# A hybrid decoder step on one core: prompt attention by head pairs, and cache loads into finished query and key tiles

## What was changed

Three parts.

**Prompt attention by pairs.** A step now handles both heads of a pair: 16 steps. PE alternates between the halves: the scores of head 0 use rows 0 to 63 of the array and those of head 1 rows 64 to 127, into different banks; the value products alternate between the two halves of the output rows. DVE scales head 0's weights, and ACT now scales head 1's (L2544 of the changed kernel); ACT copies two of three turned banks, DVE one. There are six weight buffers (three pairs) instead of three, and one buffer for turned weights instead of two.

**Cache loads during prompt attention.** `q2` and `k2` are stored pair by pair, so that the memory of pair 0 is finished early. The loads of the first three slots wait only for the scores of steps 7, 11 and 15; the fourth waits for the last output copy. The copies that make `qd`, and the product `bn` with its mask, move ahead of prompt attention (`v_own_samples`); the `qzs` copies stay behind it.

**FFN.** The high and low parts of the first six tiles of `act` are made during the last two units, three in each; then the other 16 follow as before.

```diff
@@ plan_swa @@
-            for n in range(SH * 4 + 2):
+            item("bn")
+            for n in range(SH * 2 + 2):
                 if n >= 2:
-                    item("ap", n - 2, 0)
-                    item("ap", n - 2, 1)
+                    for i in range(3):
+                        item("ap", n - 2, i)
...
@@ a_ffn, v_ffn @@
+                if final:
+                    for k in range(MR * u, MR * u + MR):
+                        v_act_low(k)
...
-            for k in range(FT):
-                L.need("a_hi", FT * l + k + 1)
-                L.did(nc.vector.tensor_tensor(alo[:, k], act[:, k], ahi(l, k).bitcast(F32), ALU.subtract), "a_lo")
-                if k == 5:
+            for k in range(2 * MR, FT):
+                v_act_low(k)
+                if k == 2 * MR:
                     v_split(L, l, (0, 0, 1))
...
-        q2 = W_.take(NG * 4 * T, "p (g f t) -> p g f t", g=NG, f=4)
-        k2 = W_.take(NG * 4 * T, "p (g f t) -> p g f t", g=NG, f=4)
+        qk = W_.take(2 * NG * 4 * T, "p (f i g t) -> p f i g t", f=4, i=2, g=NG)
+        q2, k2 = [qk[:, :, i].rearrange("p f g t -> p g f t") for i in range(2)]
...
@@ pe_attn @@
+                    for i in range(12):
+                        if i % 4 == 0:
+                            b = fill(pe, ("ap", m, i // 4))
+                        if i % 6 == 0:
+                            pe.wait_ge(S(("ap_first", "ap_second")[i // 6]), m + 1)
+                        ins = t.transpose(b[:, P * (i % 4):P * (i % 4) + P],
+                                          sc2[:, 2 * (m % 3) + i // 6, P * (i % 6):P * (i % 6) + P], ident[:])
...
+                    b = [fill(pe, ("as", n, e, 0)) for e in range(2)]
+                    for e, q in enumerate(rows_):
+                        filled(("as", n, e, 0), t.matmul(b[e][:, :], q2[q, 0, f, P * r:P * r + P], k2[q, 0, f, 0:SEQ],
+                                                         start=True, stop=True))
...
+                    for c in range(6):
+                        for e, q in enumerate(rows_):
+                            hc = slice(SD * (2 * f + e), SD * (2 * f + e) + SD)
+                            vv = Vt[:, c, 0, hc] if c < 4 else Vt[:, r, c - 3, hc]
+                            ins = t.matmul(b[q, 0:P], vv, pT2[:, P * (6 * e + c):P * (6 * e + c) + P], start=(c == 0),
+                                           stop=(c == 5), skip_group_check=True)
...
@@ a_attn @@
+                if 1 <= n <= NA:
+                    x = 16 * ((n - 1) % 3)
+                    i = 2 * ((n - 1) % 3) + 1
+                    L.need("a_inverse", n)
+                    L.did(s.activation(sc2[:, i], sc2[:, i], ACT.Copy, scale=sa[:, x + 11:x + 12]), "ap_second")
...
@@ sp_swacache @@
-                if n == 0:
-                    for i in range(2):
-                        landed(sp, ("ap", NA - 1, i))
+                if n < 3:
+                    for e in range(2):
+                        landed(sp, ("as", 4 * n + 7, e, 1))
+                    if n == 0:
+                        landed(sp, ("bn",))
+                elif n == 3:
                     landed(sp, ("ao", NA - 1))
-                    landed(sp, ("bn",))
-                    sp.wait_ge(S("qzs_ready"), 1)
                     sp.wait_ge(S("v_stored"), 32 * 6)
```

More of the change, by code:

```diff
@@ L2407, in a_first_h @@
                 a_square(L, "fo0", 2, m)
[L2411 to L2414 removed]
+        NA = SH * 2
         def pe_attn(pe):
@@ L2421, in pe_attn @@
                     landed(pe, ("qkv", u, i))
+            pe.wait_ge(S("qd_ready"), 1)
+            b = fill(pe, ("bn",))
+            for s in range(2):
+                for g in range(NG):
+                    for f in range(4):
+                        ins = t.matmul(b[32 * f:32 * f + 32, 96 * s + 32 * g:96 * s + 32 * g + 32],
+                                       qd[g][:, f, 4 * s:4 * s + 4, :].rearrange("p b n -> p (b n)"), k2[:, g, f, SEQ:],
+                                       start=(s == 0 and g == 0), stop=(s == 1 and g == 2), skip_group_check=True)
@@ L2422, in pe_attn @@
+            filled(("bn",), ins)
+            rows_ = [slice(64 * e, 64 * e + 64) for e in range(2)]
             for n in range(NA + 2):
+                m = n - 2
                 if n >= 2:
[L2424 to L2433, removed]
-                if n < NA:
[L2435 to L2440, removed]
-                    for g in (1, 2):
-                        ins = t.matmul(b[:, P * (g - 1):P * g], q2[q, g, f, P * r:P * r + P],
-                                       k2[q, g, f, P * r:P * r + P], start=True, stop=True)
-                    filled(("as", n, 1), ins)
+                    for i in range(12):
[5 more added lines that the diff above has]
+                                          sc2[:, 2 * (m % 3) + i // 6, P * (i % 6):P * (i % 6) + P], ident[:])
+                        if i % 4 == 3:
+                            filled(("ap", m, i // 4), ins)
@@ L2445, in pe_attn @@
                 if n >= 2:
-                    f, r, e = step(m)
-                    landed(pe, ("ap", m, 0))
-                    landed(pe, ("ap", m, 1))
+                    f, r = m // 4, m % 4
+                    for i in range(3):
+                        landed(pe, ("ap", m, i))
                     b = fill(pe, ("ao", m))
-                    hc = slice(SD * (2 * f + e), SD * (2 * f + e) + SD)
                     for c in range(6):
-                        vv = Vt[:, c, 0, hc] if c < 4 else Vt[:, r, c - 3, hc]
-                        ins = t.matmul(b[64 * e:64 * e + 64, 0:P], vv, pT2[:, m % 2, P * c:P * c + P],
-                                       start=(c == 0), stop=(c == 5))
@@ L2679, in v_sattn @@
                       "qzs_ready" if g == NG - 1 else None)
-            b = full(L, ("bn",))
-            for s in range(2):
-                ins = v.tensor_tensor(sx[:, s, 7 * P:], b[:, 96 * s:96 * s + 96], MN[:, s].rearrange("p g n -> p (g n)"),
-                                      ALU.add)
-                if s:
-                    free(L, ("bn",), ins)
-                else:
-                    L.did(ins)
             def masked(s):
@@ L2745, in a_sattn @@
             s_ = nc.scalar
-            landed(L.e, ("as", NA - 1, 0))
-            landed(L.e, ("as", NA - 1, 1))
+            L.need("v_stored", 32 * 6)
+            for e in range(2):
+                for i in range(2):
+                    landed(L.e, ("as", NA - 1, e, i))
             def weights(s):
```

132 lines of the change are left out of this document (75 added, 57 removed).

## The computation

```python
SWA_GROUPS = ((128, 1), (512, 4), (2048, 16))     # window, dilation
SWA_HEADS, SWA_HEAD_DIM = 8, 64
for g, (win, dil) in enumerate(SWA_GROUPS):
    k_all = kg if past_k is None else concatenate([past_k[g], kg])
    o, lse = dilated_group_attn(q[:, :, g], k_all, v_all, off, dil, win // dil + 1)
w = softmax(stack(lses), axis=0)
o = einsum('gblh,gblhd->blhd', w, stack(outs))     # merge of the three groups
y = o.reshape(bt, L, SWA_WIDTH) @ w_o

def swiglu(h, w_in, w_out):
    gu = h @ w_in
    return (silu(gu[..., :D_FF]) * gu[..., D_FF:]) @ w_out
```

## The kernel as it stood

| | |
|---|---|
| median of 3 runs | 2214.02 us (2211.15 to 2217.9) |
| profiled execution | 2214.46 us, of which the span is 2212.7 us |
| busy share of the span: PE, DVE, ACT, POOL | 89%, 48%, 32%, 7% |
| mean granted clock of TensorE | 0.941 of full speed |
| prompt attention, first score reduction to last output copy | 1290.86 to 1421.04 us |
| sample attention, from there to the first pass of the output projection | 1421.04 to 1549.03 us |

### Profiler output for the unedited kernel

How to read it: one execution, slowest core, us unless ns; L and a number is a source line. 1 busy time by engine, 2 the same in 40 slices (tenths; PEclk the granted TensorE clock), 3 DMA queues, 4 the chain that set the end, 5 groups by cost and what they waited for, 6 DMA issues and landing times.

```text
span 2212.7 us, 35064 instructions
## 1 busy us (share of the span) xinstructions
PE 1961.1 (89%) x14822; PEld 1780.5 (80%) x14822; DVE 1060.1 (48%) x1819; ACT 697.5 (32%) x1179; POOL 160.9 (7%) x205
## 2 busy tenths in 40 slices
PE   5657799977999999999999999677888799999998
PEld 4556688854999999998998977552775599999998
DVE  6669623454443334326887147631465253333422
ACT  4323214332343333224443234230333243332311
POOL 1135100001000000002000100131000000000000
PEclk9778899998999999999999989898999799999999
DMA  5533414517233322221223210196423433233131
GB/s 147 146 67 47 76 59 152 171 39 257 67 86 86 95 76 90 86 72 55 63 77 110 94 40 1 49 286 199 133 77 116 164 83 95 76 94 97 64 97 49
DMA packets 219528, 218.01 MB, mean 99 GB/s; under 512 B 16964, under 2 KB 202768, under 8 KB 217360
## 3 DMA queue, kind: packets, MB, share of 16 engines
q1 hardware_dynamic: 201296, 142.61, 22.7%
q0 software_dynamic: 17120, 70.13, 9.7%
q10 hardware_dynamic: 992, 3.54, 0.5%
HBM read 200.23 MB, written 11.83 MB: 96 GB/s over the span
## 4 chain that ended last, share of the span: by engine, by line
PE 62%; DVE 6%; DMA 5%; ACT 1%; POOL 1%; issue 1%; DVEq 0%; POOLq 0%; ACTq 0%; SPq 0%
PE ps L1522 47%; PE ps L2271 3%; PE ps L2453 2%; DMA arena<-in_cache_swa_k_dram 2%; DMA arena<-in_cache_swa_v_dram 2%; PE ps L2438 2%; DVE arena L593 1%; PE ps L1310 1%; DMA arena<-in_cache_mem_v_dram 1%; PE ps L2428 1%; DVE ring_r L2190 1%; PE ps L2260 1%; PE ps L2641 1%; PE ps L1816 1%; PE ps L2442 1%
## 5 line engine op out<-in xcount | busy, mean ns | idle before, releaser
L1522 PE MATMUL ps<-h_ffn_r,w_parts_r 128*128 128x272 f32 x3328 | 557.3, 288 | 1.5 <-DVE w_parts_r L1515 1.5
L1522 PEld LDWEIGHTS ps<-h_ffn_r,w_parts_r 128*128 128x128 f32 x3328 | 469.8, 189 | 2.1 <-DVE w_parts_r L1515 1.9
L1522 PE MATMUL ps<-h_lo_r,w_parts_r 128*128 128x272 f32 x1920 | 379.3, 288 | 0.0
L1522 PEld LDWEIGHTS ps<-h_lo_r,w_parts_r 128*128 128x128 f32 x1920 | 294.8, 188 | 0.0
L1509 ACT ACTIVATE w_parts_r<-ring 128x2048 fp32r<-128x2048 f32 (+1 forms) x76 | 128.5, 1691 | 344.9 <-PE ps L1522 344.8
L1515 DVE TENSOR_TENSOR w_parts_r<-ring,w_parts_r 128x2048 fp32r<-128x2048 f32 (+1 forms) x76 | 152.8, 2011 | 119.9 <-ACT w_parts_r L1509 119.0
L1619 DVE TENSOR_TENSOR arena<-ps,rstd 128x272 f32<-128x272 f32 (+1 forms) x176 | 69.2, 436 | 294.0 <-PE ps L1522 294.0
L571 DVE TENSOR_TENSOR arena<-arena 128x32 f32<-128x32 f32 (+7 forms) x238 | 135.6, 579 | 24.6 <-ACT arena L1895 17.2
L1522 PE MATMUL ps<-act_lo_r,w_parts_r 128*128 128x272 f32 x704 | 146.3, 289 | 0.0
L593 DVE RECIPROCAL arena<-arena 128x544 f32<-128x544 f32 (+4 forms) x43 | 115.8, 2694 | 16.0 <-ACT arena L1885 7.6
L1522 PEld LDWEIGHTS ps<-act_lo_r,w_parts_r 128*128 128x128 f32 x704 | 111.6, 190 | 0.0
(11 more groups left out here) (395 smaller groups left out, 3391.0 us busy)
## 6 DMA issues: line engine op xcount, KB each, us to landing
ring<-in_ffn_w_in_dram SPq DMA_DIRECT2D x88, 512.0 KB, 5.0
ring<-in_ffn_w_out_dram SPq DMA_DIRECT2D x16, 1408.0 KB, 6.2
ring<-in_attn_w_qkv_dram SPq DMA_DIRECT2D x18, 1024.0 KB, 5.1
ring<-in_mem_w_kv_dram SPq DMA_DIRECT2D x16, 1024.0 KB, 6.0
arena<-in_cache_mem_k_dram POOLq DMA_DIRECT2D x16, 1024.0 KB, 6.4
arena<-in_cache_mem_v_dram POOLq DMA_DIRECT2D x16, 1024.0 KB, 6.7
ring<-in_mem_w_q_dram SPq DMA_DIRECT2D x8, 1024.0 KB, 6.7
ring<-in_mem_w_o_dram SPq DMA_DIRECT2D x8, 1024.0 KB, 9.5
```

Source lines behind the costliest of these rows:

```text
L1522: last = [t.matmul(outs[h], wp[:, k, cs], x[:, half(h)], start=start and n == 0, stop=stop and n == 2) for h in range(2)]
```

## Timing with the edit

Faster: a run takes 3.4% less time than it did.

| | before | changed |
|---|---|---|
| median, us | 2212.59 (2208.36 to 2217.9, 4 runs) | 2137.31 (2136.03 to 2139.01, 4 runs) |
| ratio | 1 | 0.9659, 95% interval 0.9636 to 0.9682 |
| profiled execution, us (span) | 2214.46 (2212.7) | 2136.03 (2134.2) |
| first reduction to last output copy | 130.2 | 90.8 |
| last output copy to the output projection | 128.0 | 97.8 |

What follows compares the result with a forecast made beforehand. It took prompt attention to be bound by TensorE and the next stage by loads, with a TensorE wait in each FFN. Savings of 29.4 + 28.9 + 8.0 = 66.3 us from 2214.5 gave 2148.2, range 2134 to 2172.

Steps and rivals of the forecast that it cites:

- the pair step: Prompt attention: DVE's work of 4.39 us plus an Exp wait of 1.09 sets each step at 5.5 us.
- the 5 us for the lower clock: Start of prompt attention: TensorE at the lower clock takes 9.1 us a step, adding between 0 and 7, taken as 5.
- the end: Prompt attention's finish: last pair's reductions and Exp, 3.97 us, then inverse, copies, transposes and value products, 7.95.
- the half rate behind the FFN's wait: FFN: work behind the wait for the low part partly runs at the lower clock; its removal saves 1.7 us.
- Cache loads: Sample attention: three of 16 loads moved into prompt attention, last output copy to projection 99.1 us against 128.0, 28.9 less.
- a further early load: Sample attention: TensorE reaches the last keys at about E + 36 too, so one more early load would not help.
- Start and FFN: Start of prompt attention: first wide scores at the lower clock, 1.4 us; FFN: waits and half rate gone, 8.0 us less.
- the eighth part: FFN: the eighth low part stands behind a weight piece's split on both engines and may come 0.5 us late.
- A: Prompt attention: the array's halves don't overlap, TensorE sets the pair step at 7.5 us; 32 more, 2180. Chance 0.10.
- B: Prompt attention: the clock stays at the lower level throughout, TensorE's 9.1 us sets the step; 53 more, 2201. Chance 0.07.
- D: Prompt attention: serial halves and lower clock throughout, pair step 15.0 us; 147 more, 2295, slower than before. Chance 0.02.
- C: Sample attention: TensorE's work spaces the stage, early loads pay little, hole before load 13 15 or 20; about 2165. Chance 0.08.

Runs made afterwards that it cites:

- e8: The kernel before, unchanged, profiled a second time: 2204.95 us (one run), attention 124.0 us.
- e9: The kernel before, unchanged, profiled a third time: 2204.16 us (one run), attention 124.0 us.
- e5: The changed kernel with DVE copying the first turned bank ahead of its inverse and scaling: 2140.79 us, ratio 0.9695.
- e1: The changed kernel with no early loads, all 16 cache loads behind the last output copy: 2151.92 us, ratio 0.9735.
- e3: The kernel before with the FFN part alone added: 2202.61 us, ratio 0.9954.
- e4: The changed kernel with narrow scores and value products of one head issued ahead of the other's, not alternating: 2140.32 us, ratio 0.9686.
- e11: The changed kernel with only two early loads, the third waiting for the last output copy: 2141.50 us, ratio 0.9675.
- e10: The changed kernel, unchanged, profiled once more: 2140.79 us (one run), attention 90.9 us.

## Afterwards

### Why the prediction was right, and where its terms were off

The profiled sum was 2148.2, the profiled execution took 2136.0: 12.2 us too much, and four terms make it up.

**Prompt attention: predicted 99.4 us from first reduction to last copy (100.8 with the later start), measured 90.8.** The mechanism was right: overlap of the halves exact, DVE with the Exp's round trip as the chain, TensorE idle in each step. The sizes were off in three places. First, the pair step is 5.18, not 5.5. The copy was priced by the length in its row, 0.69, but the next instruction starts after 0.60. The scaling's 0.64 is from start to start, but from a row in which the next reduction started late; between the first two reductions of the same trace it is 1293.67 to 1294.21, 0.54, and here 0.53. Two reductions with their small operations take 2.67 from start to start, not 2.88, which had the whole length of the last operation in it. Output copy and Exp wait together are 1.18, not 1.09. Fifteen steps took 1287.22 to 1364.43, 77.2, against 82.5 (the first, which has no turned tile to copy, 4.68, the others 5.18). Second, the 5 us for the lower clock did not come: from 1292 to 1296 it was 0.57 on average and the step there still 5.18, and from 1296 on it was full. The reason given, an array used more densely, is not shown by any run: in e8 and e9 the kernel before was back at the full clock by 1295 and 1294. Third, the end took 13.6 instead of 11.9: 24 value products there took 2.76 us (1370.48 to 1373.24), at a granted clock of 0.50, where they take 1.46 in the steps. Together 5.3 + 5 - 1.7 = 8.6. The prediction allowed for a second loop only as a bound on TensorE's busy time; that a loop through TensorE with its copies lies just beside DVE's (5.31 in e5, once DVE's wait is gone) was not in it. It cost nothing here, but it is why moving the copies on one engine alone gives nothing.

**The cold stretch was read as a property of the kernel.** "Before, this lasted some 19 us" was true of one execution; in e8 and e9 it was over by 1295 and 1294. The 6 us that it added to the window before were taken for a gain of the change. How much of the median's 75 us they are is not known: the two profiles of the changed kernel (2136.03, 2140.79) are on average 76 us under the first one of the kernel before, and 66 under e8 and e9. The same holds for the half rate behind the FFN's wait (1.7 us of the sum in layer 0), which e8 and e9 do not have in that layer.

**Cache loads: predicted 28.9, measured 30.2,** its parts as described: first keys without a wait, the release of load 13 at 61 us against 59.4, a hole of about 3 us. Undone alone, the three loads are worth 17.5 to 20.5 (e1). The rest, from 126 to 128 down to 116.3 in the stage, is there in e1 as well, and so is due to what else changed ahead of the first load; `bn` and `qzs` out of its way account for some 7 of it by the issue times (E + 7.8 before, E + 0.6 in e1, with E the end of the last output copy), the other 3 to 5 were not taken apart. The remark that TensorE's own pace would make a further early load useless was not tried with a fourth; the third still paid 6 to 10 in the stage, and TensorE turned keys every 4.85 us in the changed kernel, not 5.2 to 5.3, and waited 2.82 for the last of them.

**Start and FFN: predicted -2.8 up to the first reduction, measured -3.6; behind the projection -3.8, measured -5.3.** The first agreement is luck: with e8 and e9 as the kernel before, the first reduction begins 1 to 3 us later with the change, not earlier, as its start varies by 6 us and more. The second is steadier: 663.0 to 664.9 in three profiles before, 657.0 to 660.5 in all that have the FFN part. Two waits of 0.5 are left, as foreseen for the eighth part. The FFN part alone gave 10 us (e3, by the interval 6 to 14) against 8.0.

Those errors sum to 8.6 + 1.3 + 0.8 + 1.5 = 12.2. All four have the same sign, so they added up, and the range held with 3 us to spare.

**The rivals.** A (halves in series, 2180): refuted by 0.96 and 1.46 us in the pair step; and e4, in which the value products still overlap by a fifth, shows that issuing them in series costs 5.7 in attention, not 32. B and D (clock low throughout): 1.00 from 1300 to 1365, with TensorE busy 56.4 of 65 us. The statement of the Trainium skill that was set beside B ("TensorE: Matmul & The Clock Gate", Part 4: transposes do not count as busy in the same way, and the full clock does not engage for them) is not borne out here either. Prompt attention tests it weakly, as transposes are only 1.46 of each pair step's 4.5 us of TensorE work. From 1378 to 1428 they are more: 27.4 of the 42.8 us in which TensorE was busy were turned keys, and the clock was 0.97. C: refuted by e1 and e11, and the hole before load 13 is 3 us, not 15 or 20.

### What to carry to other kernels

When two engines hand work round in a loop, write down every loop, also the one through the engine that looks idle, with its copies, and price it start to start. Here two loops stood near 5.2 us side by side: moving the copies on one engine gave nothing, on both 10 us of attention. A stretch at the lower clock has to be seen in a second profile before it is given a price. Loads moved out of a stage whose DMA engines are full, into one where they idle, were worth about their own transfer time each (17.5 to 20.5 us for three of 6.34).

### What the runs showed of the hardware

- Value products of two heads on the two halves of the output columns: 0.061 us a pass when issued in turn, 0.098 when one head's twelve stand ahead of the other's, 0.122 with one head alone. The middle value was not expected; why two batches one after another still gain a fifth was not tried.
- Twelve transposes in one go take 1.46 us (1340.85 to the next scores at 1342.31), two sets of six 1.62.
- The low-clock stretch at the start of prompt attention lasted from about 1290 to 1311 us in one execution, from 1291 to 1295 (e8) and from 1290 to 1293 (e9) in two others of the same kernel. From 1296 to 1310 TensorE was busy all the time in all three (14.00 of 14 us), and the granted clock was 0.50 in the first and 1.00 in the others.
- The same 28 value passes at the end of the cache stage take 6.2 us at a granted clock of 1.00 (e4) and 8.8 at 0.70 on average (e10).
- Loads of 58 GB/s on average beside prompt attention changed its length by 0.1 us (90.7 without, 90.8 with).
